# Modulation parts two and three: the sum over features on VectorE instead of TensorE

### What is the reference?

```python
ada = silu(c) @ w_ada + b_ada                       # (1024) @ (1024, 6144)
shift1, scale1, gate1, shift2, scale2, gate2 = split(ada, 6)
u = rms_norm(h, norm1_g) * (1 + scale1) + shift1    # 512 x 1024
proj = u @ w_in      # S5 input | q | k | v | indexer q, k, weights | gate_ssm | gate_attn
...                  # S5 scan with GLU -> y_ssm, top-k attention -> y_attn
mixed = sigmoid(g_ssm) * (y_ssm @ w_proj_ssm) + sigmoid(g_attn) * (y_attn @ w_proj_attn)
h = h + gate1 * (mixed @ w_out)
u2 = rms_norm(h, norm2_g) * (1 + scale2) + shift2
h = h + gate2 * moe_ffn(u2)                         # 64 experts, top 8, and a shared one
```

### What was edited?

Part one stays as it is. Pieces 4 to 11 are now summed by VectorE (`ada_terms`): two operations of 128 x 2048 each (weight times a column of silu(c), plus the accumulator) into `ADA`. TensorE then adds the 128 partitions with a matrix of ones, once per part (`ada_total`, 4 matmuls). Pieces 4 and 5 are summed behind the last `attended`, ahead of the GLU's product; pieces 6 to 11 between the fourth and the fifth chunk of the mix. Six pieces are loaded to memory that is free by then (`UB`, `H`, part of the work area), two pass through the ring; the order of the ring and its buffers change with it, and the second load of x to `H` comes later.

```diff
@@ -131,11 +131,11 @@
 
 
 
-    o = [("N", 0, 0, 1), ("N", 1, 0, 2), ("M", 0), ("M", 1), ("F", 0), ("X", 0), ("X", 1), ("A", 8)]
+    o = [("N", 0, 0, 1), ("N", 1, 0, 2), ("M", 0), ("M", 1), ("F", 0), ("X", 0), ("X", 1)]
     o += [("L", 0, 0), ("L", 1, 0), ("L", 1, 1), ("F", 1), ("V", 0, 0), ("N", 2, 0, 2), ("M", 2), ("F", 2), ("N", 2, 2, 4)]
-    o += [("V", 1, 0), ("V", 1, 1), ("F", 3), ("X", 2), ("A", 9), ("L", 2, 0), ("L", 2, 1), ("F", 4), ("V", 2, 0)]
+    o += [("V", 1, 0), ("V", 1, 1), ("F", 3), ("X", 2), ("L", 2, 0), ("L", 2, 1), ("F", 4), ("V", 2, 0)]
     o += [("L", 2, 2), ("N", 3, 0, 2), ("M", 3), ("V", 2, 1), ("V", 2, 2), ("F", 5), ("N", 3, 2, 4), ("F", 6), ("X", 3)]
-    o += [("A", 10), ("A", 11), ("L", 3, 0), ("L", 3, 1), ("F", 7), ("V", 3, 0), ("L", 3, 2), ("V", 3, 1), ("L", 3, 3)]
+    o += [("L", 3, 0), ("L", 3, 1), ("F", 7), ("V", 3, 0), ("L", 3, 2), ("V", 3, 1), ("L", 3, 3)]
     return o + [("V", 3, 2), ("V", 3, 3)]
 
 
@@ -196,15 +196,14 @@
 
 def stream_items():
 
-    o = [("A", n) for n in range(4)] + [("ssm", 0), ("misc", 0), ("A", 4), ("qi", 0), ("gs", 0), ("A", 5)]
-    o += [("A", 6), ("q", 0), ("A", 7), ("ga", 0), ("A", 8), ("A", 9), ("gs", 1)]
-    o += [("A", 10), ("A", 11), ("glu", 0), ("pp", 0), ("ga", 1), ("pp", 1)]
+    o = [("A", n) for n in range(4)] + [("ssm", 0), ("misc", 0), ("qi", 0), ("ga", 0), ("q", 0), ("gs", 0)]
+    o += [("glu", 0), ("gs", 1), ("pp", 0), ("ga", 1), ("A", 8), ("pp", 1), ("A", 11)]
     o += [("out", 0), ("out", 1), ("sh", 0), ("shd", 0)]
     return o
 
 
 ITEMS = {g: n for n, g in enumerate(stream_items())}
-STREAM_SLOT = [0, 1, 2, 0, 1, 2, 0, 1, 2, 0, 1, 0, 1, 2, 0, 1, 0, 1, 2, 1, 2, 0, 1, 2, 0, 1, 2]
+STREAM_SLOT = [0, 1, 2, 0, 1, 2, 0, 1, 2, 0, 0, 2, 1, 2, 0, 1, 0, 2, 0, 1, 2]
 LAST_USE = {("ssm", 0): ("ssm", 3), ("misc", 0): ("vwT", 0), ("qi", 0): ("qiT", 3), ("q", 0): ("qT", 3),
             ("glu", 0): ("glu", 3), ("out", 0): ("out", 3, 0), ("out", 1): ("out", 3, 1), ("sh", 0): ("sh", 3)}
 LAST_USE.update({(_n, _h): (_n if _n != "pp" else "ps", 4 * _h + 3) for _n in ("gs", "ga", "pp") for _h in range(2)})
@@ -305,6 +304,9 @@
         MTb = [work[:, 11008:11136], work[:, 11136:11392], work[:, 11392:11776], work[:, 11776:12288]]
         eb = [work[:, 1280 + 512 * n:1792 + 512 * n] for n in range(6)]
         max_rows = [GB[:, 512 * n:512 * (n + 1)] for n in range(2)]
+        ada_home = {4: UB[:, :], 5: Hw, 6: Hw, 7: work[:, 0:4096], 9: Hw, 10: work[:, 0:4096]}
+        ada_acc = [ADA[:, 2 * DM:4 * DM].rearrange("p (a b) -> p a b", b=DM),
+                   ADA[:, 4 * DM:7 * DM].rearrange("p (a b) -> p a b", b=DM)[:, 0:3:2]]
         yaT = a3(work[:, 4352:6400], 4)
         sab = a3(work[:, 6400:8448], 4)
         tmpv = work[:, 8448:8960]
@@ -317,7 +319,7 @@
 
         S = {}
         for n in """x_in c_in norm_in lam_in ct_in bt_in dt_in dsk_in bglu_in bias_in consts
-                c_silu dt_exp angles sines squares u_tile ada_sum ada_row ada_out ada_in pool_turn u_perm inverse root empties ov_em b_ok ba_ok ca_ok w2_ok phase_args phases zeros place_ok sums_ok scan_zero g1_in rstd_ok modulation u_ok_v u_ok_s gates_ok toeplitz
+                c_silu dt_exp angles sines squares u_tile ada_sum ada_acc ada_in_b ada_in_h ada_in_w ada_row ada_out ada_in pool_turn u_perm inverse root empties ov_em b_ok ba_ok ca_ok w2_ok phase_args phases zeros place_ok sums_ok scan_zero g1_in rstd_ok modulation u_ok_v u_ok_s gates_ok toeplitz
                 u_rows u_chunks rotated relu_done causal dist max_zero minus_ok mask_ok prob av_done y_att y2_ok mixed h_out
                 u2_tile u2_rows masks chosen ranked weighed ids_ok slots
                 group_done out_scalar out_vector vector_o scalar_o pool_o
@@ -365,8 +367,10 @@
 
         def unused(eng, g):
 
-            if g[0] == "A":
+            if g[0] == "A" and g[1] < 4:
                 eng.wait_ge(S["ada_sum"], g[1] + 1)
+            elif g[0] == "A":
+                eng.wait_ge(S["ada_acc"], g[1] - 3)
             else:
                 done(eng, LAST_USE[g])
 
@@ -506,6 +510,11 @@
                     to = GATE2 if c0 == 5 * DM else ADA[:, c0:c0 + DM]
                     sp.dma_start(to, MODD[part - 1:part, DM * half:DM * (half + 1)].broadcast_to((P, DM))).then_inc(S["ada_in"], 16)
 
+            def ada_piece_to(n, s):
+
+                part, j = n // 4, n % 4
+                sp.dma_start(a3(ada_home[n], 2), wada_k[:, 2 * j:2 * j + 2, 2048 * part:2048 * (part + 1)]).then_inc(S[s], 16)
+
             def state_tables():
 
                 for dst, pair in ((B1, ("ssm_b_re", "ssm_b_im")), (B2, ("ssm_b_im", "ssm_b_re"))):
@@ -536,22 +545,37 @@
             for g in list(ITEMS)[2:]:
                 if g == ("misc", 0):
                     state_tables()
-                if g == ("gs", 0):
+                if g == ("ga", 0):
 
                     sp.wait_ge(S["u_rows"], 16 * TT)
                     for s in range(CH):
                         sp.dma_start(UB[0:NC, 512 * (7 - s):512 * (8 - s)],
                                      UD.rearrange("(c s) n -> c s n", s=CH)[:, s, :]).then_inc(S["u_chunks"], 16)
-                if g == ("A", 8):
+                if g == ("pp", 0):
                     sp.wait_ge(S["rotated"], NQ)
+                    ada_piece_to(5, "ada_in_h")
                     taken(sp, ("y", NQ - 1))
                     bias_of_part(1)
                     bias_of_part(2)
+                    done(sp, ("yT", 3))
+                    ada_piece_to(4, "ada_in_b")
+                if g == ("A", 8):
+                    sp.wait_ge(S["ada_acc"], 2)
+                    ada_piece_to(6, "ada_in_h")
+                if g == ("pp", 1):
+                    sp.wait_ge(S["y2_ok"], 4)
+                    ada_piece_to(7, "ada_in_w")
+                if g == ("A", 11):
+                    sp.wait_ge(S["ada_acc"], 3)
+                    ada_piece_to(9, "ada_in_h")
+                    sp.wait_ge(S["ada_acc"], 4)
+                    ada_piece_to(10, "ada_in_w")
+                if g == ("out", 0):
+                    sp.wait_ge(S["ada_acc"], 6)
                     sp.dma_start(H[:], a["x"][0].rearrange("(t p) d -> p t d", p=P)).then_inc(S["x_in"], 16)
-                if g == ("A", 10):
                     rows_of_part(1)
                 load(g)
-                if g == ("ga", 1):
+                if g == ("out", 1):
                     rows_of_part(2)
 
 
@@ -1156,8 +1180,27 @@
             def ada_row(part):
 
                 dve.wait_ge(b_in[part], 64)
-                dve.wait_ge(S["ada_sum"], 4 * (part + 1))
+                dve.wait_ge(S["ada_sum"], 4 + part)
                 V.tensor_tensor(ada_rows[part], ada_rows[part], ps[5][:, :], ALU.add).then_inc(S["ada_row"], 1)
+
+            def ada_terms(n):
+
+                part, j = n // 4, n % 4
+                if n in ada_home:
+                    s = "ada_in_b" if n == 4 else "ada_in_w" if n in (7, 10) else "ada_in_h"
+                    dve.wait_ge(S[s], 16 * {4: 1, 5: 1, 6: 2, 7: 1, 9: 3, 10: 2}[n])
+                    w = a3(ada_home[n], 2)
+                else:
+                    w = a3(arrived(dve, ("A", n)), 2)
+                to = ada_acc[part - 1]
+                for k in range(2):
+                    v, col = w[:, k].rearrange("p (a b) -> p a b", b=DM), csil[:, 2 * j + k:2 * j + k + 1]
+                    if j == 0 and k == 0:
+                        link(V.tensor_scalar(to, v, col, None, ALU.mult))
+                    elif k == 0:
+                        link(V.scalar_tensor_tensor(to, v, col, to, ALU.mult, ALU.add))
+                    else:
+                        signal(V.scalar_tensor_tensor(to, v, col, to, ALU.mult, ALU.add), "ada_acc", n - 3)
 
             def rms_scale(c, count):
 
@@ -1270,7 +1313,6 @@
                     index_scores(q + 1)
             top_k(1, 0, 16)
             top_k(2, 0, 16)
-            ada_row(1)
 
             def mask(i):
 
@@ -1349,6 +1391,8 @@
             for s in range(4):
                 masked(3, s)
             attended(3)
+            ada_terms(4)
+            ada_terms(5)
 
 
             for m in range(4):
@@ -1356,9 +1400,15 @@
                 done(dve, ("glu", 3))
                 V.tensor_tensor(y2T[:, m, :].rearrange("p (c t) -> p t c", t=CH), a3(yT[:, m, :], CH), a3(eb[m], CH),
                                 ALU.mult).then_inc(S["y2_ok"], 1)
-            ada_row(2)
             dve.wait_ge(S["gates_ok"], 1)
             for d in range(KD):
+                if d == 4:
+                    for n in range(6, 12):
+                        ada_terms(n)
+                        if n == 9:
+                            ada_row(1)
+                if d == 6:
+                    ada_row(2)
                 taken(dve, ("ga", d))
                 b = done(dve, ("pa", d))
                 takes(V.tensor_tensor(mixT[:, d], b[:], sab[:, d % 4], ALU.mult), ("pa", d))
@@ -1688,13 +1738,20 @@
                 w = a3(arrived(pe, ("A", n)), 2)
                 if n == 0:
```

(23 more changed lines are left out.)

### Where does the old version spend its time?

How to read it: one execution, slowest core, us unless ns; L and a number is a source line. 1 busy time by engine, 2 the same in 40 slices (tenths; PEclk the granted TensorE clock), 3 DMA queues, 4 the chain that set the end, 5 groups by cost and what they waited for, 6 DMA issues and landing times.

```text
span 1197.0 us, 14788 instructions
## 1 busy us (share of the span) xinstructions
PE 1124.3 (94%) x5570; PEld 494.5 (41%) x5571; DVE 526.0 (44%) x1143; ACT 180.7 (15%) x385; POOL 235.5 (20%) x256
## 2 busy tenths in 40 slices
PE   4899899989999999999899999999999999997997
PEld 2344555434333444444333443444444344333332
DVE  0296666986933202437532333333332233332236
ACT  5212322232213000121000000000000000000001
POOL 6767393100000000020011111111111111111100
PEclk9899888999999999999999999999999899999999
DMA  9860441451341522025999999999999999999887
GB/s 341 214 208 18 154 131 32 159 193 54 141 133 45 175 88 71 36 80 209 380 376 420 420 412 418 416 413 419 419 420 412 391 422 401 405 408 396 327 343 309
DMA packets 87032, 323.45 MB, mean 270 GB/s; under 512 B 29400, under 2 KB 32472, under 8 KB 57264
## 3 DMA queue, kind: packets, MB, share of 16 engines
q1 hardware_dynamic: 67072, 282.93, 60.1%
q0 software_dynamic: 13488, 36.23, 7.8%
q10 hardware_dynamic: 6400, 3.33, 1.1%
HBM read 305.53 MB, written 28.33 MB: 279 GB/s over the span
## 4 chain that ended last, share of the span: by engine, by line
PE 67%; DMA 18%; DVE 10%; issue 2%; ACT 1%; SPq 1%; ACTq 0%; POOL 0%; DVEq 0%; POOLq 0%
PE ps L1677 19%; PE ps L2061 14%; PE ps L2090 6%; DMA XT<-u_rows,idx 6%; PE ps L2028 5%; PE ps L1650 5%; PE ps L1936 5%; DMA ring<-in_w_exp_up 3%; DMA ring<-in_w_exp_down 3%; PE ps L1797 3%; PE ps L2072 2%; DMA ring<-in_w_ada 2%; DMA ADA<-in_w_exp_up 2%; PE ps L1696 1%; DMA ring<-expert_rows 1%
## 5 line engine op out<-in xcount | busy, mean ns | idle before, releaser
L2061 PE MATMUL ps<-ring,XT 128*32 128x512 f32 (+1 forms) x1152 | 219.6, 608 | 9.7 <-DMA ADA<-in_w_exp_up 6.2
L1677 PE MATMUL ps<-uTs,ring 128*128 128x512 f32 (+1 forms) x416 | 185.3, 602 | 1.3 <-DVE sm L1291 1.3
L1497 DVE TENSOR_TENSOR uTs<-uTs,ps 128x256 f32<-128x256 f32 x44 | 18.5, 421 | 256.3 <-ACT uTs L1107 256.3
L1677 PEld LDWEIGHTS ps<-uTs,ring 128*128 128x128 f32 (+1 forms) x416 | 77.9, 191 | 100.5 <-issue 100.0
L844 POOL DMA_INDIRECT XT<-u_rows,idx x45 | 45.9, 1020 | 360.2 <-DVE idx L1486 333.7
L2090 PE MATMUL ps<-ring,uTs 128*32 128x512 f32 (+1 forms) x576 | 109.1, 596 | 3.4 <-DVE uTs L1501 2.3
L1545 DVE SCALAR_TENSOR_TENSOR uTs<-ps,gat,ADA 128x512 f32<-128x512 f32 x88 | 62.0, 746 | 113.3 <-PE ps L2090 78.6
L2061 PEld LDWEIGHTS ps<-ring,XT 128*32 128x32 f32 (+1 forms) x1152 | 63.0, 121 | 116.3 <-issue 113.3
L1107 ACT ACTIVATE uTs<-ps 128x256 f32<-128x256 f32 x44 | 16.9, 385 | 479.2 <-PE ps L2061 332.3
L2061 PE MATMUL ps<-ADA,XT 128*32 128x512 f32 (+1 forms) x320 | 87.6, 604 | 0.0
L2028 PE MATMUL ps<-ring,XT 128*128 128x512 f32 x192 | 84.4, 592 | 0.0
(11 more groups left out here) (355 smaller groups left out, 1387.4 us busy)
## 6 DMA issues: line engine op xcount, KB each, us to landing
ring<-in_w_exp_gate SPq DMA_DIRECT2D x52, 1024.0 KB, 14.5
ring<-in_w_exp_up SPq DMA_DIRECT2D x52, 1024.0 KB, 22.5
ring<-in_w_exp_down SPq DMA_DIRECT2D x52, 1024.0 KB, 23.4
ring<-in_w_ada SPq DMA_DIRECT2D x12, 2048.0 KB, 11.5
ring<-in_w_in SPq DMA_DIRECT2D x7, 2048.0 KB, 8.9
ADA<-in_w_exp_gate SPq DMA_DIRECT2D x12, 1024.0 KB, 15.9
ADA<-in_w_exp_up SPq DMA_DIRECT2D x12, 1024.0 KB, 22.8
ADA<-in_w_exp_down SPq DMA_DIRECT2D x12, 1024.0 KB, 24.2
```

The costliest lines, as they stand in the source:

```text
L1677: ins = mm(b[0:rows_, 0:cols], l, r, start=(k == 0), stop=(k == len(chunks) - 1))
L2061: ins = mm(a3(ps[0][c, :], 2), xgT[par][:, k, c], wgu[r][:, k], start=(k == 0), stop=(k == KD - 1))
```

### How long did it take before?

| what | value |
|---|---|
| median of 3 runs | 1199.35 us |
| span of the profiled execution | 1197.0 us |
| TensorE busy | 1124.3 us (94%) |
| VectorE busy | 526.0 us (44%) |
| all matmuls of the modulation (L1696), 12 pieces | 29.0 us, 192 records |
| load of a 2 MB block of `w_in`, issue to landing | 8.9 us median, 7 loads |
| load of a 2 MB piece of `w_ada`, issue to landing | 11.5 us median, 12 loads (7.4 to 22.4) |

### Faster or slower?

The kernel now needs 0.51% more time.

| | before | after |
|---|---|---|
| median of 7 runs each | 1197.31 us (1196.09 to 1199.91) | 1204.24 us (1199.80 to 1206.93) |
| span of the profiled execution | 1197.0 us | 1205.2 us |
| TensorE busy | 1124.3 us | 1120.5 us |
| VectorE busy | 526.0 us | 564.2 us |

The ratio after to before is 1.0051, 95% interval 1.0038 to 1.0065: about 6 us slower. I had forecast 5 us faster, and the time lies outside my range.

What follows compares the result with a forecast made beforehand. Ahead of the experts TensorE was taken to bound most stretches, VectorE the top-k and the attention's first half. 9.7 gained - 1.9 for totals - 2.5 for the late gate block = about 5 us faster, 1194 us; range 1188 to 1201 us.

Steps and rivals of the forecast that it cites:

- The late gate block costs 2 to 3 us: Gate block gs 0, after the last index-query projection: TensorE idles 6 us, mostly within the old Toeplitz wait; 2 to 3 lost.
- The removed pieces are worth 9.7 us: Ahead of the experts: taking the matmuls of eight pieces (4 to 11) off TensorE gains 9.7 us gross.
- Pieces 5 and 6: On the chain with 2.83 and 3.57 us; part is the low clock, so 4.5 of the 6.4 us counted as gain.
- Piece 7: Ends about when VectorE's top-k does; removing it gains 1.6 us.
- Pieces 8 to 11: Pieces 8 and 9 fill waits for VectorE, gain 0; pieces 10 and 11 stand on the chain, gain 3.6 us.
- piece 8: Fills a wait for VectorE, so removing it gains 0.
- Two totals cost 1.9 us: Two totals added on TensorE, half a piece each, cost 1.9 us in all.
- VectorE's sums delay nothing: Sixteen 128x2048 operations, 2.45 us each: four fit idle ahead of the GLU's product, twelve run under TensorE work; no chain delay.
- The rival that I named: gs 0 lands ten microseconds late, clock low behind it, VectorE's terms end after the GLU: 1203 us; slower by over 0.2%: 0.15.
- Piece 4: Stands ahead of a wait for the Toeplitz blocks and hides in it; removing it gains 0.

### Why was the prediction wrong?

The main cause: in the new order of loads the first gate block (2 MB of weights for the gate of the S5 branch) waits for a buffer that is free only behind the last index-query projection. It lands 10.1 us after its issue at 117 us, and TensorE idles 7.3 us. With the gate block loaded early and everything else of the change kept, the kernel took 1194.9 us (0.9976 of before) instead of 1204.2 (1.0051); with that one load delayed in the kernel before, 1203.3 (1.0043).

- **"The late gate block costs 2 to 3 us": mis-sized, 6.0.** I put TensorE's idle at 6 us, of which the old wait for the Toeplitz blocks (small writes of 8 to 64 KB that the first y product of the S5 scan reads) would hide most. By the two traces the gate's projection started 5.3 us later, counted from the last index-query projection, and 2.2 us of that did hide in the old wait. What I left out is what the idle does to the clock: behind it the projection took 10.1 us instead of 7.1. 5.3 - 2.2 + 3.0 is 6.1; the first y product came 6.0 us later.

- **"The removed pieces are worth 9.7 us": wrong, and the larger error.** In the traces before and after, the stretches with them became 2.9 us shorter (0.3 in the S5 part, 0.4 ahead of the logits, 2.2 in the attention). With the matmuls of all eight cut in the kernel before, the time was 1.0006 of before (0.9995 to 1.0017). A group's duration on the chain of waits was no measure of its worth:
  - Pieces 5 and 6, put at 4.5 us, were worth 0.3 us by the traces before and after, and with those two alone cut the time was 1.0004 (0.9992 to 1.0017). Their dense matmuls ran while the clock was low, and small products of 64 columns behind them near the full clock; without them the small products took 3.68 instead of 2.00 us. From the place of piece 5 to the end of the next gate projection it took 12.8 to 13.7 us in five profiled kernels with a piece there and 13.0 to 14.1 us in seven without. In the pair of profiles most alike ahead of it, taking the piece away gained 0.5 of its 3.6 us.
  - Piece 7, put at 1.6 us, gave 0.4: I had looked at VectorE only, but after the change the first logits of the attention wait 1.16 us for ScalarE, which evicts the query projections and then loads a function table (1.28 us), as it did before, when piece 7 hid it. The row of TensorE's timeline after the change:

```profile
251.19 2.11 PE L1905 MATMUL ps<-kT,XT 64*128 64x128 f32 x24 [1.16 <-ACT XT L966]
```

  - Pieces 8 to 11, put at 3.6 us, gave 2.2. For piece 8, 0 was right: eight matmuls put back in its place left the time level.

- **"Two totals cost 1.9 us": nearly right.** The stretch with them is 2.4 us longer, and doubling them added 1.7 us to it.

- **"VectorE's sums delay nothing": right.** An operation of 128x2048 took 2.35 us (2.45 estimated); with fourteen of the sixteen cut to 64 columns, no stretch ahead of the router changed by more than 0.2 us. The two that only multiply (tensor_scalar) took 1.28 to 1.29 us. The Trainium skill, "VectorE: DVE Perf Modes", "The perf-mode tier table", gives twice the rate for fp32 tensor_scalar with its data in SBUF and 1227 ns at 2048 elements; the trace agrees, 4 to 5% above it.

- **The rival that I named: half right.** It had the gate block landing late with the clock low behind it, and VectorE's terms ending after the GLU, for 1203 us. The first half came true. The second did not, for VectorE still idled 1.6 us ahead of the GLU's product. That 1203 is near the measured 1204.2 is in part luck: what filled the gap is that the removed pieces gave 2.9 us and not 9.7.

- **What I had missed on the other side.** Before, two pieces of 2 MB were loaded beside the Toeplitz blocks, and the 64 KB block took 10.9 us to land; with the pieces gone and the gate early it took 6.2 us. That ends the wait of 2.2 us, and with the 1.9 us of piece 4 that are gone ahead of the gate's projection it makes nearly all of the 4.3 us by which the early-gate kernel is ahead at the first y product. Piece 4 was worth nothing only as long as that wait hid it. This is most of what the change gains, and it comes from the order of the work: with pieces 4, 5 and 6 only one step later in TensorE's order, and nothing on VectorE, the kernel took 1194.6 us (0.9971).

- **The rest of the 8.2 us between the two profiled spans** is 0.8 us ahead of the last index-query projection and 1.8 us behind the router's counts. The 0.8 us can't be put down to the change: that point lay at 108.4 to 110.3 us in profiles of the kernel before and of its variants whose work up to there is the same. Behind the counts, the clock fell in one profile and not in the other, after the same idle. These are TensorE's rows of the router's counts before and after:

```profile
546.34 1.10 PE L1986 MATMUL ps<-UB,ones 128*128 128x64 f32 x8 [2.20 <-DVE UB L1408]
```

```profile
552.70 1.78 PE L2041 MATMUL ps<-UB,ones 128*128 128x64 f32 x8 [2.20 <-DVE UB L1458]
```

From there to the first load of an expert's weights it was 5.3 us before and 8.4 after; 1.3 of the 3.1 us came back later. It need not belong to the change: of two kernels with the change and the gate early that are identical in this part, one took 8.5 us and the other 5.3, and with two pieces cut from the kernel before it was 8.4. I have no experiment that settles what decides it. The Trainium skill, in the section on the clock gate, "TensorE: Matmul & The Clock Gate", "Part 1: The HAM clock gate", says that the gate watches the engine in a rhythm of its own, not reset by the kernel's start; that would fit.

### What carries over to other kernels?

Where TensorE idles for short times, a dense piece of work on its chain may be worth nothing: ask at which clock the work behind it will run once the piece is gone, and test by cutting the matmuls before moving them to another engine. When a change also alters the order of loads, follow each block from the moment its buffer comes free to its first use, add the slow restart behind a wait to the wait itself, and look at what lands beside it. Try a change of order alone first: here a reordering in five lines gained as much as the best form of the change. And compare a short stretch over several profiles before you read a gain of 1 or 2 us from it: here the same work took 77.3 us in one and 80.1 in another.

### What did the runs show of the hardware?

- With 7.3 us of idle ahead, 16 records of fp32 128x512 took 10.1 us instead of 7.1; with 4.5 us of idle, 10.15. The restart cost the same 3 us.
- A write of 64 KB from SBUF to SBUF landed after 2.3 to 2.4 us with no load of 2 MB beside it, after 6.2 us beside one, 10.9 beside two and 15.4 beside three.
- In 8 us without any idle of TensorE, behind 4 us at a granted clock of 0.57 and 0.55, the granted clock was 0.79 with the 3.6 us of dense matmuls at the start and 0.59 without them.
- After the same idle of 2.2 to 2.3 us ahead of the same matmuls, groups of four fp32 records of 128x128 took 0.67 us in one profile and 0.42 in another (granted clock 0.61 and 1.00 over the 4 us from 132 us). These are the kernel before and the one with two later pieces cut, which are alike up to there.
